# Hybrid decoder block on eight cores: the prefix rows of chunks 18 to 31 transposed by DMA instead of by TensorE and ScalarE

## The chip, the cores and the metric

The kernel runs on the 8 cores of one Trainium2 chip. Each core executes the same program on its own half sequence (4096 of 8192 rows of one of 4 batches); the cores exchange nothing. The metric is the device time of the slowest core in microseconds (us). A run of this kernel can be told from another when they differ by about 2%.

## The reference

One decoder layer with model width 1024. What matters here is the first matrix work, the retention mixer:

```python
h = rmsnorm(x, pre_mix_norm[l])
proj = h @ w_in[l]
q_r, k_r, v_r, g_r, q_s, k_s, v_s, gate_r, gate_s = jnp.split(proj, SPLIT_IDX, axis=-1)
ret = retention_chunkwise(q_r..., k_r..., v_r...)      # chunks of 128 rows
...
kv = jnp.einsum('bnjhd,bnjhe->nbhde', k_dec, v)
def step(s, kv_n):
    return chunk_decay * s + kv_n, s
_, s_prev = lax.scan(step, zeros, kv)
```

Retention carries a state of 128 x 256 for each of 4 heads from chunk to chunk. After the mixer come its output projections, sliding-window attention with its own projection, an output projection with a norm, and an MLP of width 4096 with squared ReLU; all of them are also computed, in later stages that the change leaves alone.

## The kernel before, in words

A core that computes the second half of a sequence needs the retention state at its start. It doesn't get it from the other core but computes it from the 32 chunks of 128 rows before its own (`xprev`; zeros for a core that has the first half, so that all cores do the same work). This is the **prefix stage**, the first 146 us of the program. Then come the first stage (32 own chunks: projections, retention, attention), the second (output projections), the MLP's up and down parts. They follow each other on every engine.

The state is the sum over all prefix rows of (decayed, normed key) x (value), and value = row x weights. So the prefix stage forms N = sum of row x key (1024 x 512, kept in `nt`) and multiplies N by the value weights once at the end (line 745). For each chunk i:

- GpSimd (POOL) loads the rows, two chunks to a transfer, as bf16 into `xb[p % 8]`, p = i // 2 (line 527). The transfer converts from float32, and so runs in GpSimd's own DMA queue (q0 in the profile). GpSimd's order is: loads 4 to 15, and after loads 5, 8, 10, 12 and 14 eight transfers each of weights (lines 532, 554). Before load p it waits for `pe_ptr` (transposes done), and from p = 8 on for `pe_pn`, that is, until the outer products of the chunks that lie in its buffer are done.
- TensorE transposes the chunk: `tr(i)`, 8 matmuls of 128 x 128 against the identity (line 392) into a PSUM bank; ScalarE copies the bank to `pxT[i % 2]` (line 443), and also takes the row sums of squares (line 436).
- TensorE multiplies by the key weights: `keys(i)`, 8 matmuls of 512 columns (line 403). VectorE scales the product by decay and norm (lines 462 to 473) into `pkd`.
- TensorE forms the outer products of four chunks in eight parts (`outer`, line 413: 4 matmuls of 512 columns a part); two parts go with each i, three chunks and more behind. VectorE adds them to `nt` (line 484).
- VectorE centres the value weights (`centre`, lines 493 to 498) at i = 5, 8, ..., 26 and norms own rows (`xs`, line 879) at i = 28 and 30.

TensorE's order is written out in the code: `keys(i)`, `tr(i + 2)`, `outer` twice. SyncE (SP) issues the other transfers through the hardware queue (q1). In the prefix stage these are the float32 key weights, and then for k = 0 to 7 the value weights `wvf` (line 587, 512 KB each), each from k = 2 on only when VectorE has centred k - 2 (`ve_wv`), with the loads of own rows (`xin`, line 1083) ahead of k = 5 and 6. After that it issues DMA transposes: of own normed rows (`xT`, line 1104), of keys (`kdec`, line 1139) and of probabilities (`PTs`, line 1146).

Of the kernel before, what the change touches and what calls it, by code (L numbers as in the profile page):

```python
# [7 lines left out]
BF16 = mybir.dt.bfloat16  # L8
# [6 lines left out]
NX = 32  # L15
# [3 lines left out]
NSF, NSM = 13, 9  # L19
NU = 52  # L20


# [62 lines left out]
def build():  # L85
# [42 lines left out]
    sb = Sb(nc)  # L128
# [48 lines left out]
    bias = sb([128, 8, 256], BF16, "bias")  # L177
    sg = sb.ring(2, [128, 1024], F32, "sg")
    Sbf = sb.ring(2, [128, 1024], BF16, "Sbf")
    qrT = sb.ring(2, [128, 4, 128], BF16, "qrT")  # L180
# [27 lines left out]
    vm = sb.ring(2, [128, 4], F32, "vm")  # L208
    pxT = sb.ring(2, [128, 8, 128], BF16, "pxT")
    assert sb.off <= top  # L210

# [163 lines left out]
    DOWN_COPIES = ((2, 0), (5, 3))  # L375

    def part_at(s):
        return 64 * (s // 2 + 1) if s < 16 else 512 + 16 * ((s - 16) // 2 + 1)
# [5 lines left out]
    def pe_prefix(pe):  # L384
# [11 lines left out]
        def keys(i):  # L396
            pe.wait_ge(ac_pxT, i + 1)
            if i == 0:
                pe.wait_ge(ve_wk, 8)
            if i >= 2:  # L400
                pe.wait_ge(ve_pkd, i - 1)
            for k in range(8):
                ins = pe.matmul(bank[2 + i % 2][:], lhsT=pxT[i % 2][:, k, :], rhs=wk[:, k, :],  # L403
                                start=(k == 0), stop=(k == 7))
            ins.then_inc(pe_pk, 1)
# [13 lines left out]
        for i in range(NX):  # L419
            keys(i)  # L420
            if i + 2 < NX:
                tr(i + 2)
            if i >= 4:
                outer(i // 4 - 1, 2 * (i % 4))
                outer(i // 4 - 1, 2 * (i % 4) + 1)
# [3 lines left out]
    def act_prefix(act):  # L429
        for i in range(NX):  # L430
            act.wait_ge(ld_xp[i // 2 % 8], 16 * (i // 16 + 1))
            if i >= 1:
                act.wait_ge(ac_pss, i)
            if i >= 4:
                act.wait_ge(ve_prd, i - 3)
            act.activation(out=junk[:], in_=xb[i // 2 % 8][:, i % 2, :], func=AF.Square,
                           accum_out=pss[i % 4][:, 0:1]).then_inc(ac_pss, 1)
            act.wait_ge(pe_ptr, i + 1)
            if i >= 2:
                act.wait_ge(pe_pk, i - 1)  # L440
            if i == 20 or i == 24:
                act_squares(act, -1 if i == 20 else 0)
            act.copy(out=pxT[i % 2][:], in_=bankh[i % 2][:, 0:1024].rearrange("p (k t) -> p k t", k=8)
                     ).then_inc(ac_pxT, 1)
# [71 lines left out]
    def pool_prefix(pool):  # L516
# [5 lines left out]
        def load(p):  # L522
            if p >= 8:
                pool.wait_ge(pe_pn, 8 * ((p - 8) // 2 + 1))
                pool.wait_ge(pe_ptr, min(2 * (p - 8) + 2, NX))
                pool.wait_ge(ac_pss, min(2 * (p - 8) + 2, NX))
# [17 lines left out]
        for p in range(4, 16):  # L544
            pool.wait_ge(pe_ptr, 2 * (p - 4) + 1)
            load(p)
# [15 lines left out]
    def sp_prefix(sp):  # L562
# [6 lines left out]

        sp.wait_ge(ve_wk, 8)  # L570
        sp.wait_ge(po_kr, 8)
        for k in range(8):
            if k >= 2:
# [11 lines left out]
            if k == 6:  # L585
                load_rows(sp, 0)
            sp.dma_start(out=wvf[k % 2][:], in_=w_in_d[k * 128:(k + 1) * 128, VR:VR + 1024]).then_inc(ld_wv[k % 2], 16)

    def pe_first(pe):
# [13 lines left out]
        def qr(c):  # L605
            pe.wait_ge(ld_xT[c % 3], xT_at(c))
            if c == 0:
                pe.wait_ge(ld_qr, 128)
                pe.wait_ge(ac_pxT, NX)
            else:  # L610
                pe.wait_ge(ac_v, 2 * c - 1)
# [938 lines left out]
    def pe_up(pe):  # L1550
# [15 lines left out]
        for n in range(NQ):  # L1566
# [3 lines left out]
            if g == 0:  # L1570
                pe.wait_ge(ld_wt[q], 16)
            if q == 0:
# [316 lines left out]
    def pe_down(pe):  # L1889

        def product(g, p, b, first, lhs):
            if g == 0:
                pe.wait_ge(ld_wt[p], 48)
            for k in range(16):
# [270 lines left out]
```

## Time and profile before

| | us |
|---|---|
| three runs | 2005.88, 2010.17, 2065.18 |
| median | 2010.17 |
| profiled execution, its own time | 2002.74 |
| its span, core 7, the slowest | 2001.2 |
| spans of the eight cores | 1991.5 to 2001.2 |
| TensorE busy | 1940.2 (97%) |
| VectorE busy | 1182.2 |
| ScalarE busy | 838.6 |
| GpSimd busy | 786.3 |

The profiled execution's time is its span and 1.5 us around it. A share of the span is an average over stages: only what the prefix stage shows, from 0 to 146 us, bears on what the change touches. In the tables of rows a queue q0 is GpSimd's and q1 is SyncE's; a "DMA share" is the time of all packets over that of 16 engines, and may pass 1, since packets of two queues on one engine overlap in it.

### The profile page before, as it was taken

The numbers are of one execution on the slowest core, as the hardware profiler recorded it, in microseconds if no ns is written. First come the engines' busy times: TensorE is split into PE (matmuls) and PEld (weight loads), VectorE is DVE, ScalarE is ACT, GpSimd is POOL, SyncE is SP. The second block draws the span as 40 slices with busy tenths as digits, with TensorE's granted clock in tenths as the row PEclk, the third lists the DMA queues.
The fourth block names the chain that finished last, engine by engine and source line by source line (L and its number), as shares of the span: only waits on it lengthen the run. The fifth ranks groups of instructions, "written<-read, shape, count | busy, mean of one in ns | idle before, by whom it ended". The sixth has DMA issues, their size and how long they took to land.

```text
span 2001.2 us, 49713 instructions; the slowest of 8 cores (1991.5 to 2001.2 us)
## 1 busy us (share of the span) xinstructions
PE 1940.2 (97%) x16428; PEld 1366.1 (68%) x16428; DVE 1182.2 (59%) x2283; ACT 838.6 (42%) x1820; POOL 786.3 (39%) x1008
## 2 busy tenths in 40 slices
PE   6998999999999999999999999999999999999997
PEld 3556667677777787787877878888888744444443
DVE  4875777777777634444443455666665555555553
ACT  4544555555555423233232336666666511111111
POOL 3403544444442245455522223666663222222221
PEclk9999999999999999999999999999999999999999
DMA  9959898988878996988446547566666874444441
GB/s 173 203 101 164 198 207 196 206 200 199 189 190 157 168 244 171 249 210 205 143 139 170 115 159 242 169 185 185 188 187 197 276 276 169 170 178 169 169 178 64
DMA packets 343578, 368.00 MB, mean 184 GB/s; under 512 B 214816, under 2 KB 269216, under 8 KB 338464
## 3 DMA queue, kind: packets, MB, share of 16 engines
q1 hardware_dynamic: 323712, 324.96, 59.2%
q0 software_dynamic: 15296, 22.55, 8.0%
q10 hardware_dynamic: 4320, 17.30, 2.6%
q8 instruction: 138, 2.26, 0.5%
q14 instruction: 112, 0.92, 0.2%
HBM read 210.87 MB, written 125.83 MB: 168 GB/s over the span
## 4 chain that ended last, share of the span: by engine, by line
PE 81%; DMA 6%; DVE 4%; issue 4%; ACT 3%; SPq 1%; POOL 0%; DVEq 0%; ACTq 0%; POOLq 0%
PE bank L1895 19%; PE bank L1556 12%; PE bank L1217 11%; PE bank L601 10%; PE bank L1210 8%; PE bank L595 7%; PE bank L1272 5%; DMA PTs<-P 2%; PE bank L403 2%; PE bank L413 2%; DMA xb<-xprev 1%; DMA u_s<-uo 1%; DVE uf L1715 1%; ACT P L824 1%; PE bank L720 1%
## 5 line engine op out<-in xcount | busy, mean ns | idle before, releaser
L1556 PE MATMUL bank<-hb,wu 128*128 128x256 bf16 x2560 | 303.7, 272 | 10.7 <-DVE hb L1680 4.6
L1895 PE MATMUL bank<-wv,uc 128*128 128x512 bf16 x1280 | 281.5, 379 | 0.3 <-issue 0.3
L1556 PEld LDWEIGHTS bank<-hb,wu 128*128 128x128 bf16 x2560 | 246.5, 98 | 49.1 <-issue 18.9
L601 PE MATMUL bank<-winA,xT 128*128 128x512 bf16 (+1 forms) x1288 | 247.7, 347 | 1.3 <-issue 1.3
L1217 PE MATMUL bank<-xTg,wg 128*128 128x256 bf16 x2048 | 235.3, 273 | 0.0
L1895 PEld LDWEIGHTS bank<-wv,uc 128*128 128x128 bf16 x1280 | 125.2, 98 | 151.5 <-issue 0.7
L1217 PEld LDWEIGHTS bank<-xTg,wg 128*128 128x128 bf16 x2048 | 200.6, 98 | 27.2
L595 PE MATMUL bank<-xT,winA 128*128 128x128 bf16 x3336 | 202.4, 219 | 1.7 <-DMA xT<-xs 1.7
L595 PEld LDWEIGHTS bank<-xT,winA 128*128 128x128 bf16 x3336 | 189.2, 98 | 9.1 <-issue 1.8
L601 PEld LDWEIGHTS bank<-winA,xT 128*128 128x128 bf16 x1288 | 114.0, 98 | 109.2 <-issue 3.0
L1419 POOL TENSOR_TENSOR mT<-t,t 128x512 bf16<-128x512 f32 x64 | 81.2, 1269 | 193.9 <-DVE t L1378 193.9
L1556 PE MATMUL bank<-hT,wu 128*128 128x256 bf16 x1024 | 132.7, 272 | 1.3 <-ACT ud L1618 1.0
L2037 POOL TENSOR_TENSOR dss<-dss 128x1 f32<-128x1 f32 x32 | 13.5, 423 | 292.6 <-ACT junk L1940 292.6
L824 ACT ACTIVATE P<-bank,nm 128x256 bf16<-128x256 f32 x256 | 105.5, 471 | 47.4 <-DVE nm L918 44.7
L1769 POOL TENSOR_TENSOR uo<-u 128x512 bf16<-128x512 f32 x64 | 68.5, 1070 | 142.8 <-ACT u L1622 142.8
L1210 PE MATMUL bank<-retTg,wro 128*128 128x256 bf16 x1024 | 122.2, 272 | 0.1
L1895 PE MATMUL bank<-wv,uT 128*128 128x512 bf16 x512 | 115.7, 379 | 0.0
L1272 PE MATMUL bank<-wo,mT 128*128 128x512 bf16 x512 | 113.3, 379 | 1.1 <-POOL mT L1419 1.1
L1707 DVE TENSOR_TENSOR ud<-ud,bank 128x512 f32<-128x512 f32 x64 | 44.0, 687 | 115.4 <-ACT ud L1618 95.1
L1375 DVE TENSOR_TENSOR t<-bank,sgr 128x512 f32<-128x512 f32 x64 | 44.2, 691 | 112.6 <-PE bank L1210 112.3
L918 DVE CUSTOM_DVE_ANT_0 bank<-bank,bias,nsink 128x256 f32<-128x256 f32 x256 | 108.7, 487 | 1.6 <-PE bank L691 1.5
L1556 PEld LDWEIGHTS bank<-hT,wu 128*128 128x128 bf16 x1024 | 99.3, 98 | 15.1 <-issue 3.8
(139 smaller groups left out, 3272.1 us busy)
## 6 DMA issues: line engine op xcount, KB each, us to landing
uT<-u_s SPq DMA_DIRECT2D x16, 2048.0 KB, 8.9
u_s<-uo SPq DMA_DIRECT2D x104, 256.0 KB, 3.4
xin<-x SPq DMA_DIRECT2D x32, 512.0 KB, 5.6
xres<-x SPq DMA_DIRECT2D x32, 512.0 KB, 5.6
out<-xres SPq DMA_DIRECT2D x32, 512.0 KB, 3.7
cx<-out SPq DMA_DIRECT2D x16, 1024.0 KB, 4.9
out<-cx SPq DMA_DIRECT2D x32, 512.0 KB, 2.9
wv<-wv_s SPq DMA_DIRECT2D x14, 1024.0 KB, 9.6
```

The source lines that it names most:

```text
L595: ins = pe.matmul(bank[b][:, t * 128:(t + 1) * 128], lhsT=lhs(k), rhs=xT[c % 3][:, k, :], start=(k == 0), stop=(k == 7))
L601: ins = pe.matmul(bank[b][:, off:off + n], lhsT=xT[c % 3][:, k, :], rhs=winA[:, k, c0:c0 + n], start=(k == 0), stop=(k == 7))
L824: ins = act.activation(out=P[:, half, g * 2 + r, :], in_=bank[(6 if half == 0 else 4) + g][:, r * 256:(r + 1) * 256], func=AF.Exp, scale=- ...
L918: dve.tensor_tensor_reduce(out=s, in0=s, in1=bias[:, h, :], scale=1.0, scalar=nsink[:, h:h + 1], op0=ALU.add, op1=ALU.min, accum_out=nm[c ...
L1210: ins = pe.matmul(bank[b][:, t * 256:(t + 1) * 256], lhsT=w[:, k, c0 + t * 128:c0 + (t + 1) * 128], rhs=src[:, k, :], start=(k == 0), stop ...
L1217: ins = pe.matmul(bank[b][:, t * 256:(t + 1) * 256].rearrange("p (c t) -> p c t", c=2), lhsT=wg[:, k, c0 + t * 128:c0 + (t + 1) * 128], rh ...
L1272: ins = pe.matmul(bank[4 + 2 * cc + ct][:], lhsT=mT[g % 2][:, dt, cc * 128:(cc + 1) * 128], rhs=wo[:, dt, ct * 512:(ct + 1) * 512], start= ...
L1375: dve.tensor_tensor(out=t1[n % 2][:], in0=bank[2][:], in1=sgr[n % 2][:], op=ALU.mult).then_inc(ve_t1, 1)
L1419: pool.tensor_tensor(out=mT[g % 2][:, 2 * j:2 * j + 2, :].rearrange("p k t -> p (k t)"), in0=t1[n % 2][:], in1=t2[n % 2][:], op=ALU.add).t ...
L1556: ins = pe.matmul(bank[b][:, t * 256:(t + 1) * 256], lhsT=wu[q][:, p - 1, k, t * 128:(t + 1) * 128], rhs=rhs(k), start=(first and t == 0 a ...
L1769: pool.tensor_tensor(out=uo[n % 3][:, k, k, :], in0=src[n % 2][:], in1=src[n % 2][:], op=ALU.mult).then_inc(po_q, 1)
L1895: ins = pe.matmul(bank[b][:], lhsT=lhs(k // 2, k % 2), rhs=wv[p][k // 8][:, k % 8, :], start=(first and k == 0), stop=(k == 15), skip_grou ...
```

## The change

From chunk `TD` = 18 on, TensorE no longer transposes and ScalarE no longer copies. SyncE issues a DMA transpose for each chunk (`turn`), from `xb` straight to `pxT`, a ring of four now (two more buffers, in the space of `Sbf`, which is not used before the first stage). It needs the chunk's rows (`ld_xp`) and waits for `keys(i - 4)` (`pe_pk`). The completion is counted in `ld_wt[i % 4]`, semaphores of the later stages, whose counts there are raised by what the prefix has added. SyncE's loads of `wvf` are put between the transposes: in one written order, k = 6 behind `turn(20)` and k = 7 behind `turn(23)`. GpSimd's wait for `pe_ptr` ahead of a load becomes one for `ac_pss`, ScalarE's sums of squares.

```diff
+TD = 18
...
+    sbf_at = sb.off
     Sbf = sb.ring(2, [128, 1024], BF16, "Sbf")
...
+    pxT += [sb.at(sbf_at + 2048 * i, [128, 8, 128], BF16, "pxT") for i in range(2)]
...
+    def px_at(i):
+        return 16 * len(range(TD + (i - TD) % 4, i + 1, 4))
...
         def keys(i):
-            pe.wait_ge(ac_pxT, i + 1)
+            if i < TD:
+                pe.wait_ge(ac_pxT, i + 1)
+            else:
+                pe.wait_ge(ld_wt[i % 4], px_at(i))
...
-                ins = pe.matmul(bank[2 + i % 2][:], lhsT=pxT[i % 2][:, k, :], rhs=wk[:, k, :],
+                ins = pe.matmul(bank[2 + i % 2][:], lhsT=pxT[i % 4][:, k, :], rhs=wk[:, k, :],
...
-            if i + 2 < NX:
+            if i + 2 < TD:
                 tr(i + 2)
...
-            act.wait_ge(pe_ptr, i + 1)
-            if i >= 2:
-                act.wait_ge(pe_pk, i - 1)
             if i == 20 or i == 24:
                 act_squares(act, -1 if i == 20 else 0)
-            act.copy(out=pxT[i % 2][:], in_=bankh[i % 2][:, 0:1024].rearrange("p (k t) -> p k t", k=8)
+            if i >= TD:
+                continue
+            act.wait_ge(pe_ptr, i + 1)
+            if i >= 4:
+                act.wait_ge(pe_pk, i - 3)
+            act.copy(out=pxT[i % 4][:], in_=bankh[i % 2][:, 0:1024].rearrange("p (k t) -> p k t", k=8)
...
         for p in range(4, 16):
-            pool.wait_ge(pe_ptr, 2 * (p - 4) + 1)
+            pool.wait_ge(ac_pss, 2 * (p - 4) + 1)
             load(p)
...
-        for k in range(8):
+        def turn(i):
+            sp.wait_ge(ld_xp[i // 2 % 8], 16 * (i // 16 + 1))
+            if i >= 4:
+                sp.wait_ge(pe_pk, i - 3)
+            sp.dma_start_transpose(out=pxT[i % 4][:], in_=xb[i // 2 % 8][:, i % 2, :]).then_inc(ld_wt[i % 4], 16)
+
+        def values(k):
             if k >= 2:
                 sp.wait_ge(ve_wv, k - 1)
...
+        for i in range(2, NX):
+            if i >= TD:
+                turn(i)
+            k = (i - 2) // 3
+            if i % 3 == 2 and k < 8:
+                values(k)
...
-                pe.wait_ge(ac_pxT, NX)
+                pe.wait_ge(ac_pxT, TD)
...
-                pe.wait_ge(ld_wt[q], 16)
+                pe.wait_ge(ld_wt[q], px_all[q] + 16)
...
-                pe.wait_ge(ld_wt[p], 48)
+                pe.wait_ge(ld_wt[p], px_all[p] + 48)
```

What SyncE issues near the end of the prefix stage, before (`wvf` is a value-weight load, `xin` own rows, `xT<-xs` the first transposes of own rows; `ve_wv` counts centred value weights, `ve_xs` normed rows):

```order
L1083 DMA xin_99<-xprev 128x1024 [waits ve_wv]
L587 DMA wvf_146<-w_in 128x1024
L1083 DMA xin_98<-x 128x1024 [waits ve_wv]
L587 DMA wvf_145<-w_in 128x1024
L587 DMA wvf_146<-w_in 128x1024 [waits ve_wv]
L1104 DMA_TRANSPOSE xT_87<-xs_101 128x8x128 [waits ve_xs]
L1104 DMA_TRANSPOSE xT_85<-xs_100 128x8x128 [waits ve_xs]
```

and now (`pxT<-xb` are the new transposes, which wait for rows, `ld_xp`, and for key products, `pe_pk`):

```order
L1109 DMA xin_99<-xprev 128x1024 [waits ve_wv]
L604 DMA wvf_146<-w_in 128x1024
L587 DMA_TRANSPOSE pxT_157<-xb_127 128x8x128 [waits ld_xp1,pe_pk]
L587 DMA_TRANSPOSE pxT_158<-xb_127 128x8x128 [waits ld_xp1,pe_pk]
L587 DMA_TRANSPOSE pxT_155<-xb_128 128x8x128 [waits ld_xp2,pe_pk]
L1109 DMA xin_98<-x 128x1024 [waits ve_wv]
L604 DMA wvf_145<-w_in 128x1024
L587 DMA_TRANSPOSE pxT_156<-xb_128 128x8x128 [waits ld_xp2,pe_pk]
L587 DMA_TRANSPOSE pxT_157<-xb_129 128x8x128 [waits ld_xp3,pe_pk]
L587 DMA_TRANSPOSE pxT_158<-xb_129 128x8x128 [waits ld_xp3,pe_pk]
L604 DMA wvf_146<-w_in 128x1024 [waits ve_wv]
L587 DMA_TRANSPOSE pxT_155<-xb_130 128x8x128 [waits ld_xp4,pe_pk]
```

Three transposes now stand behind the sixth load of `wvf`, and the two last loads of `wvf` and the load of `xin` stand among them; all of this is one queue.

What TensorE does at chunk 16, before (`pxT`-matmuls are the key products, `ident`-matmuls the transposes of chunk 18, `pkd`-matmuls outer products):

```order
L403 MATMUL bank<-wk_134,pxT_155 128x512 [waits ac_pxT,ve_pkd]
L403 MATMUL bank<-wk_134,pxT_155 128x512 x7
L392 MATMUL bank<-ident_43,xb_127 128x128 [waits ld_xp1,ac_pxT]
L392 MATMUL bank<-ident_43,xb_127 128x128 x7
L413 MATMUL bank<-pkd_139,xb_132 128x512 [waits ve_pkd,ve_pn]
L413 MATMUL bank<-pkd_140,xb_132 128x512
L413 MATMUL bank<-pkd_141,xb_133 128x512
L413 MATMUL bank<-pkd_142,xb_133 128x512
L413 MATMUL bank<-pkd_139,xb_132 128x512 [waits ve_pkd,ve_pn]
L413 MATMUL bank<-pkd_140,xb_132 128x512
L413 MATMUL bank<-pkd_141,xb_133 128x512
L413 MATMUL bank<-pkd_142,xb_133 128x512
```

and now:

```order
L414 MATMUL bank<-wk_134,pxT_155 128x512 [waits ac_pxT,ve_pkd]
L414 MATMUL bank<-wk_134,pxT_155 128x512 x7
L424 MATMUL bank<-pkd_139,xb_132 128x512 [waits ve_pkd,ve_pn]
L424 MATMUL bank<-pkd_140,xb_132 128x512
L424 MATMUL bank<-pkd_141,xb_133 128x512
L424 MATMUL bank<-pkd_142,xb_133 128x512
L424 MATMUL bank<-pkd_139,xb_132 128x512 [waits ve_pkd,ve_pn]
L424 MATMUL bank<-pkd_140,xb_132 128x512
L424 MATMUL bank<-pkd_141,xb_133 128x512
L424 MATMUL bank<-pkd_142,xb_133 128x512
```

The transposes have gone from between the key product and the outer products; the rest stands as it did.

## Rows read from the trace of the kernel before

**Rows 1.** The profile's page, first line.

```profile
span 2001.2 us, 49713 instructions; the slowest of 8 cores (1991.5 to 2001.2 us)
```

**Rows 2.** Stretches: us, busy PE to POOL, clock, DMA share, GB/s.

```profile
20.00:116.00 96.00, 95.42 (x590) 49.40 (x589) 74.53 (x165) 55.71 (x83) 35.65 (x63) 1.00 1.08 191
124.00:130.00 6.00, 6.00 (x41) 3.17 (x40) 5.20 (x12) 3.13 (x5) 0.00 (x0) 1.00 0.00 0
180.00:190.00 10.00, 8.11 (x64) 4.50 (x64) 6.63 (x22) 2.84 (x6) 3.07 (x5) 0.83 1.16 206
```

**Rows 3.** ScalarE, 0 to 290 us: count, busy, mean ns, idle.

```profile
L443 ACT COPY pxT<-bank 128x1024 bf16<-128x1024 bf16 x32 | 32.3, 1009 | 39.5 <-PE bank L392 39.1
```

**Rows 4.** TensorE's timeline: start us, us, line, tiles, count, idle.

```profile
88.09 1.89 PE L403 MATMUL bank<-wk,pxT 128*128 128x512 bf16 x8
89.82 0.61 PE L392 MATMUL bank<-ident,xb 128*128 128x128 bf16 x8
90.27 1.89 PE L413 MATMUL bank<-pkd,xb 128*128 128x512 bf16 x8
91.99 1.89 PE L403 MATMUL bank<-wk,pxT 128*128 128x512 bf16 x8
...
107.59 1.89 PE L403 MATMUL bank<-wk,pxT 128*128 128x512 bf16 x8
110.07 0.61 PE L392 MATMUL bank<-ident,xb 128*128 128x128 bf16 x8 [0.58 <-DMA xb<-xprev]
```

**Rows 5.** VectorE's timeline, the same columns.

```profile
88.87 0.69 DVE L473 TENSOR_TENSOR pkd<-bank,pss 128x512 bf16<-128x512 f32 x1 [0.24 <-DVE pss L467]
...
99.81 0.14 DVE L462 TENSOR_SCALAR pss<-pss 128x1 f32<-128x1 f32 x1
...
111.27 0.15 DVE L462 TENSOR_SCALAR pss<-pss 128x1 f32<-128x1 f32 x1
```

**Rows 6.** VectorE's waits, 75 to 124, 124 to 139.3: us, times, longest.

```profile
DVE nt L484 <- PE bank L413: 1.4, 5, 0.6
DVE pkd L473 <- PE bank L403: 0.4, 1, 0.4
...
DVE pkd L473 <- DVE pss L467: 1.2, 5, 0.2
```

**Rows 7.** Chain of waits: start us, us, what.

```profile
139.26 7.07 PE bank L413 x32
```

**Rows 8.** SyncE's timeline: when transfers were issued.

```profile
76.70 0.50 SPq L587 DMA_DIRECT2D wvf<-w_in  x1
...
88.40 11.88 SPq L587 DMA_DIRECT2D wvf<-w_in  x2
```

**Rows 9.** Issued at 76.7 and 97.8 us: us to landing.

```profile
wvf<-w_in SPq DMA_DIRECT2D x1, 512.0 KB, 11.7
...
xb<-xprev POOLq DMA_DIRECT2D x1, 512.0 KB, 26.0
```

**Rows 10.** One DMA transpose alone, 131 to 134 us: share, landing.

```profile
q1 hardware_dynamic: 1056, 0.26, 44.9%
...
xT<-xs SPq DMA_TRANSPOSE x1, 3.1
```

**Rows 11.** Queues, 80 to 86 us: packets, MB, share of 16 engines.

```profile
q1 hardware_dynamic: 268, 1.00, 57.5%
q0 software_dynamic: 356, 0.41, 48.4%
```

**Rows 12.** Queues, 618.5 to 625 us, then 619 to 621.4 us.

```profile
q0 software_dynamic: 384, 0.69, 63.4%
q1 hardware_dynamic: 1577, 0.40, 54.5%
...
q0 software_dynamic: 240, 0.43, 108.4%
```

**Rows 13.** SyncE's timeline at that place.

```profile
618.86 4.78 SPq L1146 DMA_TRANSPOSE PTs<-P  x2
```

More of the change, by code:

```diff
@@ L375, in build @@
     DOWN_COPIES = ((2, 0), (5, 3))
+    def px_at(i):
+        return 16 * len(range(TD + (i - TD) % 4, i + 1, 4))
+    px_all = [px_at(NX - 4 + (i - NX) % 4) for i in range(4)] + [0] * 4
     def part_at(s):
@@ L524, in load @@
                 pool.wait_ge(pe_pn, 8 * ((p - 8) // 2 + 1))
-                pool.wait_ge(pe_ptr, min(2 * (p - 8) + 2, NX))
+                pool.wait_ge(pe_ptr, min(2 * (p - 8) + 2, TD))
                 pool.wait_ge(ac_pss, min(2 * (p - 8) + 2, NX))
@@ L568, in sp_prefix @@
         sp.dma_start(out=nsink[:], in_=sinks_d[0:1, :].partition_broadcast(128)).then_inc(ld_sk, 16)
-        sp.wait_ge(ve_wk, 8)
-        sp.wait_ge(po_kr, 8)
-        for k in range(8):
+        def turn(i):
[4 more added lines that the diff above has]
+        def values(k):
             if k >= 2:
@@ L587, in sp_prefix @@
             sp.dma_start(out=wvf[k % 2][:], in_=w_in_d[k * 128:(k + 1) * 128, VR:VR + 1024]).then_inc(ld_wv[k % 2], 16)
+        sp.wait_ge(ve_wk, 8)
+        sp.wait_ge(po_kr, 8)
+        for i in range(2, NX):
[4 more added lines that the diff above has]
+                values(k)
     def pe_first(pe):
```

## The prediction

> **What bounds the kernel now.** I began with the page's first line [rows 1] and went at once to the stretch the change touches, the prefix stage from 0 to 146 us; all later stages start from its end and are left alone, so a us gained or lost there is a us of the span. There I read the busy time by stretch [rows 2], the timelines of TensorE and VectorE [rows 4, 5], who VectorE waited for [rows 6], and the transfers [rows 8 to 12].
>
> TensorE looks like the bound. Its turn for one chunk, from one key product to the next, is 88.09 to 91.99 us, 3.90 us, without a gap, of which the transposes take 89.82 to 90.27, 0.45 us [rows 4]. But two others run close behind it. VectorE's three-chunk pattern, which has one centring in it, takes 11.46 us from 99.81 to 111.27 [rows 5], 3.82 a chunk; and from 75 to 124 us VectorE waited for TensorE 1.4 + 0.4 = 1.8 us in all, from 124 to 139.3 us never [rows 6]. The 16 DMA engines have a share of 1.08 from 20 to 116 us [rows 2]: they are full, and TensorE already waits for rows once, 0.58 us at 110.07, for chunk 26 [rows 4]. So three resources are within a few per cent of each other. The DMA engines fall idle only after the last rows land: that load is issued at about 97.8 us and takes 26.0 us [rows 9], to 123.8; from 124 to 130 us the share is 0.00 [rows 2]. The stage's last outer products start at 139.26 us [rows 7].
>
> **What goes.** From TensorE 14 times 0.45 = 6.3 us. From ScalarE 14 copies of 1.009 us, 14.1 us [rows 3]; ScalarE waited 39.1 us for the banks before these copies, so this is worth nothing by itself. What TensorE's 6.3 us are worth is capped by VectorE: the transposes gone are those between 78 and 130 us, and there VectorE waited for TensorE 1.8 us [rows 6]. **The gain is at most 1.8 us**, if rows and transposed rows always come in time.
>
> Free of charge: the wait of GpSimd's loads on ScalarE's sums instead of the transposes. The loads from the eighth on are gated by outer products of old chunks and by the queue; sums of chunk 2(p-4) come as early as its transposes did. If that cover went, a load would start later by one sum and one copy, some 2 us. The ring of four lets early copies run sooner, where nobody waits: 0. The raised counts in later stages: 0, as all are reached by 150 us.
>
> **What comes, first term: the DMA engines.** A turned chunk is 128 x 1024 bf16, the size of an `xT` transfer. One such alone keeps the queue busy for 44.9% of 3 us of all 16 engines, **1.35 us**, and lands 3.1 us after its issue [rows 10]. The rows must be in before they can be turned, so in place of TensorE's 0.45 us the full engines get 1.35 us per chunk. Chunks 18 to 29 are turned before the last rows (chunks 30 and 31) have landed: 12 x 1.35 = 16.2 us of work put into a stretch without room. GpSimd's queue was never empty there, so its last load lands at 123.8 + 16.2 = 140.0 us.
>
> Bounds of this term. Below: 0, if transposes pass in time that packets of the other queues leave. Above: from 618.5 to 625 us transposes run beside GpSimd's loads; q1 is busy 54.5% of 6.5 us for 1577 packets where one transposed chunk is 1056 [rows 12, 10], 3.54 x 1056/1577 = 2.37 us a chunk, so 28.4 us for twelve. I take 1.35, as the full engines of the prefix stage lose what a transfer costs alone, and overlapped busy time counts some of it twice.
>
> The Trainium skill, "Advanced Engine Details and Errata", X-Bar Transpose, says that transposing transfers are as fast as plain ones, at 350 to 400 GB/s. The trace doesn't agree: 0.26 MB in 1.35 us [rows 10] are 194 GB/s. By the page's figure a chunk would be an estimated 0.70 us, twelve 8.4 us, and the forecast below 7.8 us lower.
>
> **Second term: from the last rows to the last outer products.** `turn(30)` is issued when they land; with the engines empty by then it lands 3.1 us later [rows 10], at 143.1. Before, tr(30) needed rows only by 125.7. Then come keys(30), two outer parts, keys(31), two outer parts, each 1.73 us (88.09 to 89.82) [rows 4]: 6.9 us, to 150.0. VectorE is idle for us by then and not late. The last 32 outer products start at 150.0 instead of 139.26: **+10.7 us**.
>
> **Third term, which the second swallows:** SyncE's queue is in order. The sixth `wvf` is issued at 76.70 and lands 11.7 us later, at 88.4 [rows 8, 9]. `turn(18)` stands behind it and lands at about 88.4 + 1.35 = 89.8. TensorE wants chunk 18 at 84.19 (88.09 less 3.90) less two transposes, 83.3 [rows 4]: it waits 6.5 us. VectorE scaled chunk 18 only at 88.87 [rows 5], since a centring kept it; now it can at 91.5. So 2.7 us reach VectorE here, some 4 by chunk 20 as its outer sums then follow TensorE, and by 11.46 us for three chunks against TensorE's 11.7 it gets back at most a few tenths. This delays `wvf` 7 (issued at 88.40 + 11.88 - 0.5 = 99.8, on VectorE's centring [rows 8]) to 104, and GpSimd's loads that wait for outer products by 4; the queue in front of them is still full, so the rows don't come later for it. Then chunk 26 waits: rows at 109.9 + 7 x 1.35 = 119.3, turned by about 126 against 115.5 before, less what TensorE saved. All of it is inside the +10.7, as each wait is over before the last rows land. SyncE's issues, 14 of 1.2 us or more (4.78 for two in a crowd [rows 13]), lie in time in which it waits.
>
> **Fourth term, not in the sum:** TensorE will stand idle for some us three times. From 170 to 180 us it was busy 6.38 of 10, and from 180 to 190 the granted clock is 0.83 [rows 2], that is, 3.4 of 10 us at 1.2 GHz instead of 2.4, which costs up to 1.7 us. Once in the last stretch would add 1.7; it goes to the range.
>
> **Sum.** 2002.7 + 10.7 = 2013.4 us for a profiled execution. The profiled execution before is 7.4 below the median of the runs and 3.1 below the lowest. I put the new runs' median the middle of these, 5.3 us, above 2013.4, since the before's highest run pulls its median: **2019 us**.
>
> **Rivals.** (1) *Nothing lost, something gained.* If the plain transfers leave room, term one is 0: rows of chunk 30 at 123.8, turned by 127 to 130, when TensorE wants them (131.74 less up to 6.3). What decides is whether chunk 18 comes by 86 us; if so VectorE sets the pace and the result is -1.8, if it comes at 89.8 the result is about +3. For it: a share over 1 means that packets of two queues overlap, and transposes touch no HBM. Against it: from 80 to 86 us, when 268 packets of q1 pass with a busy share of 57.5%, q0 falls to 48.4% [rows 11], so one queue's time is the other's loss. Time: 2013 - 7 = 2006 to 2011. Chance 0.25, of which the faster half 0.12.
>
> (2) *Transposes starve behind GpSimd's queue.* From 619 to 621.4 us only q0 has packets, 108.4%, though two transposes were issued from 618.86 on [rows 12, 13]; they move when q0 is drained. In the prefix stage q0 isn't drained before chunk 27's rows, since the next load waits for an outer product that itself waits for chunk 19. Then chunk 18 comes at 110 + 3 = 113; the next load goes out at about 120, and q0 (load, eight weights, load) is busy for another 12 us, behind which chunk 24 is turned by 135, against 107.59 before [rows 4]: +27 us, 2035. It decides if a transposing transfer takes over 4 us beside a full q0. For it are these rows; against it, that 384 packets may just have been fetched first, and that plain packets of q1 weren't starved from 80 to 86 us [rows 11]. The Trainium skill, "DMA: Bandwidth & Descriptors", Queues, rings and completion order, says that an engine goes round its queues by whole packets; by that rule a transposing transfer gets a large piece at each turn and doesn't starve. Chance 0.17.
>
> (3) *The first rivals' middle:* transposes cost 2.4 us each in the crowd; 12 x 2.37 = 28.4, so 12.2 more than forecast: 2031. It is the upper end of my forecast rather than a case of its own.
>
> **How the numbers follow.** Forecast, +6 to +17 us: 0.55. Rival 1: 0.25. Rival 2: 0.17. Something else: 0.03. The likeliest gives 2019. The range goes from 2007, inside rival 1, to 2035, the price of rival 2, and leaves out about 2 in 10. No case comes near 2%, 40 us, which is what a measurement of this kernel can tell from no change: within 2% 0.97, slower 0.02, faster 0.01.
>
> **What would show it.** In the changed kernel's profile: the DMA share stays over 1 until about 135 to 140 us instead of 116; the last `xb` lands near 140; TensorE's waits in front of the key products for `pxT` come to some 15 us, the largest at chunks 18, 26 and 30; VectorE has gaps before its scaling; the last outer products start near 150; stages behind are shifted by as much. It is wrong if the last rows land at 124 to 130 us (rival 1), or if no transposing packets are seen while q0 is busy (rival 2).

## The result, and the profile after

The median went from 2011.08 to **2034.16 us**. The ratio of the runs is **1.0126, interval 1.011 to 1.0142**, some 25 us (22 to 28.5) and under 2%. The profiled execution is one of 2034.29 us, against 2002.74 before, which was a quick one: the two differ by 31.5 us, more than the medians. Some executions run with a lower clock on one half of the chip and take longer; the ratios leave them out, which leaves e9 a single run and no ratio, and of e4, profiled in such an execution, only waits and landing times are read. The page's first line answers to [rows 1]:

```profile
span 2032.7 us, 49459 instructions; the slowest of 8 cores (2019.3 to 2032.7 us)
```

TensorE's waits from 60 to 185 us (engine, line, what it waited for: us in all, times, longest), and its timeline (start us, us, line, tiles, count, idle time before), to be held against [rows 4, 7]:

```profile
PE bank L414 <- DMA pxT<-xb: 31.3, 3, 15.7
PE bank L424 <- DVE pkd L486: 1.6, 2, 1.3
```

```profile
80.34 1.89 PE L414 MATMUL bank<-wk,pxT 128*128 128x512 bf16 x8
82.06 1.89 PE L424 MATMUL bank<-pkd,xb 128*128 128x512 bf16 x8
99.65 3.19 PE L414 MATMUL bank<-wk,pxT 128*128 128x512 bf16 x8 [15.70 <-DMA pxT<-xb]
102.68 1.89 PE L424 MATMUL bank<-pkd,xb 128*128 128x512 bf16 x8
110.75 3.57 PE L414 MATMUL bank<-wk,pxT 128*128 128x512 bf16 x8 [6.17 <-DMA pxT<-xb]
114.11 2.82 PE L424 MATMUL bank<-pkd,xb 128*128 128x512 bf16 x8
...
140.19 3.40 PE L414 MATMUL bank<-wk,pxT 128*128 128x512 bf16 x8 [9.45 <-DMA pxT<-xb]
...
171.23 7.07 PE L424 MATMUL bank<-pkd,xb 128*128 128x512 bf16 x32 [1.30 <-DVE pkd L486]
```

The key products of chunks 18, 19 and 24 wait 15.7, 6.2 and 9.5 us for their transposed rows. This is core 6, the slowest; on the eight cores these waits come to 21.7 to 31.3 us, median 27.6. The last 32 outer products start at 171.23 instead of 139.26 us, 32.0 later (on core 7, the core shown of before, at 168.76, 29.5 later; over the eight cores 25 to 32 us later, from 138.2 to 140.5 before to 164.5 to 171.2 now). Why so late is in the SyncE timeline and the transfers. SyncE's timeline:

```profile
77.19 0.46 SPq L604 DMA_DIRECT2D wvf<-w_in  x1
77.80 25.34 SPq L587 DMA_TRANSPOSE pxT<-xb  x3
103.25 0.52 SPq L1109 DMA_DIRECT2D xin<-x  x1
103.81 0.44 SPq L604 DMA_DIRECT2D wvf<-w_in  x1
104.40 13.03 SPq L587 DMA_TRANSPOSE pxT<-xb  x3
124.06 0.33 SPq L604 DMA_DIRECT2D wvf<-w_in  x1
124.55 30.71 SPq L587 DMA_TRANSPOSE pxT<-xb  x8
```

The `wvf` issued at 77.19 us and the transposes whose issue began at 77.80 and 79.69 us (chunks 18 and 19) have these times to landing, against 3.1 us for a transpose alone in [rows 10]:

```profile
wvf<-w_in SPq DMA_DIRECT2D x1, 512.0 KB, 11.4
...
pxT<-xb SPq DMA_TRANSPOSE x1, 21.6
...
pxT<-xb SPq DMA_TRANSPOSE x1, 30.8
```

So `wvf` landed at 88.6 us, chunk 18 at 99.4 and chunk 19 at 110.5. Of the 21.6 us, 10.8 passed before the `wvf` ahead in the same queue had landed and 10.8 behind it; chunk 19 took 11.1 more. TensorE wanted chunk 18 at 83.95 us (99.65 less 15.70).

The queues while TensorE stands, 90 to 104 us, and then 114 to 118 us, when GpSimd's queue is empty (packets, MB, share of 16 engines):

```profile
q0 software_dynamic: 1560, 1.90, 92.0%
q1 hardware_dynamic: 1604, 0.40, 36.2%
...
q1 hardware_dynamic: 2758, 1.30, 114.1%
```

Both queues have work for all of the 14 us, and each gets nearly the same *number* of packets (from 90 to 98 us on all eight cores, within 2%). GpSimd's are 1.2 KB each on average, SyncE's 0.25 KB. A transposed chunk is 1056 packets [rows 10], so 14 us pass one and a half chunks. With the queue to itself SyncE gets 2758 through in 4 us, and from 116 to 118 us, transposes alone, 2194 packets (0.55 MB), that is, 0.96 us for the 1056 packets of a chunk.

GpSimd's timeline shows what the first wait sets off. Its next load was issued at about 92.8 us before; now it stands 34.18 us for an outer product (the first line is of before, the others of now):

```profile
92.84 0.73 POOL L527 DMA_DIRECT2D xb<-xprev  x1 [9.90 <-PE bank L413]
...
82.65 0.78 POOL L540 DMA_DIRECT2D xb<-xprev  x1
117.61 0.73 POOL L540 DMA_DIRECT2D xb<-xprev  x1 [34.18 <-PE bank L424]
118.33 4.28 POOL L545 DMA_DIRECT2D winA<-w_in  x8
122.53 0.79 POOL L540 DMA_DIRECT2D xb<-xprev  x1
```

The stretches (us, busy PE to POOL, clock, DMA share, GB/s) show the same from TensorE's side: 0.35 us of work in 90 to 100 us, and the granted clock at 0.50, its lower level, 1.2 GHz:

```profile
90.00:100.00 10.00, 0.35 (x1) 0.14 (x2) 0.00 (x0) 1.15 (x2) 0.00 (x0) 0.50 1.26 167
...
130.00:140.00 10.00, 0.74 (x4) 0.13 (x2) 5.09 (x10) 2.30 (x4) 0.00 (x0) 0.65 1.20 183
```

**The balance of the 32.0 us:** 31.3 of waits; 5.4 of half clock behind them (groups of 3.19, 3.57, 2.82 and 3.40 us where 1.89 is normal); 1.1 of new waits for VectorE; less 6.3 of transposes gone and some 0.6 us that TensorE waited for rows before. That makes 30.9.

### The profile page after: what moved, and what is told of

It reads as the page before. It is cut to its first block, busy times and chain, and to the rows that moved or that the text cites. A ratio compares the mean times of both kernels' runs of the same rounds, so it can differ in the third digit from the quotient of the medians.

```text
span 2032.7 us, 49459 instructions; the slowest of 8 cores (2019.3 to 2032.7 us)
## 1 busy us (share of the span) xinstructions
PE 1939.4 (95%) x16316; PEld 1361.8 (67%) x16316; DVE 1183.3 (58%) x2283; ACT 824.6 (41%) x1806; POOL 786.1 (39%) x1008
## 4 chain that ended last, share of the span: by engine, by line
PE 78%; DMA 7%; DVE 5%; issue 4%; ACT 3%; SPq 1%; POOL 1%; DVEq 0%; ACTq 0%; POOLq 0%
PE bank L1921 18%; PE bank L1582 12%; PE bank L1243 11%; PE bank L627 9%; PE bank L1236 8%; PE bank L621 6%; PE bank L1298 5%; DMA PTs<-P 3%; DMA pxT<-xb 2%; PE bank L414 2%; PE bank L424 2%; DMA u_s<-uo 1%; ACT P L850 1%; DVE uf L1741 1%; PE bank L746 1%
## 5 line engine op out<-in xcount | busy, mean ns | idle before, releaser
L1582 PE MATMUL bank<-hb,wu 128*128 128x256 bf16 x2560 | 304.3, 273 | 10.8 <-ACT u L1671 4.7
```

Of the source, the lines that this page charges most:

```text
L1582: ins = pe.matmul(bank[b][:, t * 256:(t + 1) * 256], lhsT=wu[q][:, p - 1, k, t * 128:(t + 1) * 128], rhs=rhs(k), start=(first and t == 0 a ...
```

## The experiments

In e1 to e4 and e13 to e16 the kernel before took some 2027 us, on one chip, in e5 to e12 some 2004 us, on another; so ratios to the kernel before of the same session are given, and "end" is a time within a profile. Lines and times are of the slowest core; "over the cores" stands before the median of all eight in the same execution. Within one execution the ends of the cores lie 2 to 9 us apart, so small differences between slowest cores say little.

The theory, after the result: a transposing transfer is many small packets, which beside GpSimd's full queue pass only one for one; the rival theories were engine time (the forecast), the order of SyncE's queue (behind `wvf`), and the transposing itself. Each experiment is an edit of the changed kernel unless it says before. Where the end of the prefix stage is given, it is the start of the last 32 outer products (before 139.26, changed kernel 171.23; over the cores 139.3 and 167.9).

### e1_no_turns

```diff
-            else:
-                pe.wait_ge(ld_wt[i % 4], px_at(i))
...
-            if i >= TD:
-                turn(i)
```

> The changed kernel without its 14 DMA transposes and with nothing in their place: chunks 18 to 31 are multiplied from what the four buffers still hold. It prices the part that was taken away. VectorE sets the pace (my first term): it waited for TensorE only 1.8 us after 75 us, so -0.5 to -2.5 us against the kernel before, ratio 0.9988 to 0.9998, and TensorE now waits for VectorE. TensorE sets the pace: all of 14 x 0.45 = 6.3 us are gained, ratio 0.997. In both cases the other 25 us of the change belong to the transposes.

Measured: ratio 0.9987 (0.9975 to 0.9999), end of stage 137.71. TensorE's waits:

```profile
PE bank L422 <- DVE pkd L484: 2.9, 2, 2.4
```

With transposes free of charge the gain is 1.6 us at the stage's end, over the cores 2.4, and it is VectorE that now makes TensorE wait. That is the cap on what this change could win (by the ratio 0.2 to 5 us). All of the loss belongs to the transposes.

### e2_plain_rows and e3_plain_pieces

e2 moves each chunk by two plain copies of whole rows (2048 and 1536 bytes to a partition, 448 KB in 256 pieces); e3 by plain copies in 256-byte pieces, 1024 to a chunk, like a transpose's.

```diff
-            sp.dma_start_transpose(out=pxT[i % 4][:], in_=xb[...][:, i % 2, :])...
+e2          sp.dma_start(out=pxT[i % 4][:]..., in_=xb[...][:, i % 2, :])...
+e2          sp.dma_start(out=spare[i % 4][:], in_=xb[...][:, i % 2, 0:768])...
+e3          for a in range(2):
+e3              sp.dma_start(out=pxT[i % 4][:, 4 * a:4 * a + 4, :],
+e3                           in_=xb[...][:, i % 2, :].rearrange("p (b a t) -> p a b t", b=4, a=2)[:, a])...
```

> Each DMA transpose is replaced by two plain copies in the same queue at the same place, with the same waits: the chunk's rows straight to the buffer (256 KB, pieces of 2048 bytes), and three quarters of them again to a spare place, so that the bytes and the engines' time come near a transpose's (448 KB in 256 pieces against 256 KB in 1024 pieces). The layout is that of the rows, not the transposed one. Theory A (one for one: the engines serve one 256-byte piece of a transpose for each large packet of GpSimd's queue, so that a transfer of 1024 pieces takes about 10 us beside it): with 16 pieces an engine in place of 64 the waits for the buffers fall from 31 us to 5 or less, ratio to the kernel before 1.000 to 1.004. Theory B (the recorded one: engine time is what is added, 1.35 us a chunk, in a full stretch): about the changed kernel's time, ratio 1.008 or more. Theory C (queue order behind wvf): chunk 18 still comes at about 90 us and the ratio is 1.001 to 1.003.

> Each DMA transpose is replaced by plain copies of the chunk in pieces of 256 bytes, 1024 of them in two transfers, in the same queue at the same place; blocks land in another order and are not transposed. Theory A (number of pieces beside GpSimd's queue): as slow as the transposes, ratio 1.009 to 1.015, waits for the buffers 25 us or more. Theory D (the transposing path itself is slow beside other traffic): as fast as plain rows, ratio under 1.004.

Measured: e2 1.0061 (1.0044 to 1.0079), end 152.48; e3 1.0089 (1.0056 to 1.0123), end 162.13. TensorE's waits in e2, then in e3:

```profile
PE bank L415 <- DMA spare<-xb: 14.1, 2, 8.7
```

```profile
PE bank L414 <- DMA pxT<-xb: 24.4, 4, 13.8
```

and the queues, e3's from 90 to 98 us and e2's from 86 to 92 us:

```profile
q0 software_dynamic: 1130, 1.26, 91.6%
q1 hardware_dynamic: 1147, 0.28, 26.4%
...
q0 software_dynamic: 499, 0.72, 68.6%
q1 hardware_dynamic: 500, 0.81, 41.8%
```

Without any transposing, small pieces go one for one with GpSimd's, and TensorE waits 24.4 us, where the changed kernel has 31.3 (over the cores 23.1 and 27.6; e2 13.6). Whole rows go one for one too, carry 1.75 times the bytes and cost less. Their time on the engines is hardly smaller: 0.418 x 6 x 16 / 500 = 0.08 us a packet, times 256 packets over 16 engines 1.3 us a chunk, against 1.35 of a transpose alone. So the number of packets counts, and not the bytes or the engine time.

I had expected e2's waits to fall to 5 us or less, and they were 14.1. The second copy of chunk 18 in e2 has this time to landing:

```profile
spare<-xb SPq DMA_DIRECT2D x1, 192.0 KB, 13.8
```

Most of it is spent behind the `wvf` in the same queue, which landed at 87.6: from there chunk 18 took 3.9 us with whole rows, some 8.8 with pieces (87.5 to 96.3 in e3) and 10.8 with transposes. TensorE wanted it at 83.0, so of its 8.7 us in e2 some 4.5 are the order of the queue. The transposes are dearer than e3 by 7 us of waits and 9 us of stage, over the cores by 4.5 and 5.9. The intervals of the two ratios overlap, so this is shown by the traces alone.

### e4_td24 and e5_td30

```diff
-TD = 18
+TD = 24    (e4)
+TD = 30    (e5)
```

> TD = 24: eight chunks, 24 to 31, are turned by DMA instead of 14. Theory A: GpSimd's queue is full until about 124 us; chunk 24 is turned behind the last wvf (landing at about 108), one for one, so not before about 116 against 107.6, chunk 25 not before 124, and then the queue is empty and all others are quick: +10 to +16 us, ratio 1.005 to 1.008. Theory B: six transposes before the last rows, 6 x 1.35 = 8.1 us less the 5.7 us that the end has to spare: +2 to +3 us, ratio 1.001.

> TD = 30: only chunks 30 and 31 are turned by DMA, after the last rows have landed at 124 us and both queues are empty. A transpose then lands in 3 to 4 us, before TensorE wants the chunk (131.6). One for one and engine time both say no loss: ratio 0.9990 to 1.0005. If a fixed cost of turning rows that have just landed is the cause, 1.001 to 1.002.

Measured: e4 1.0061 (1.0038 to 1.0083). It has one wait for rows, at chunk 24 (119.14 us), behind a transpose that landed 18.4 us after its issue:

```profile
PE bank L414 <- DMA pxT<-xb: 12.2, 1, 12.2
```

e5 0.9987 (0.9964 to 1.001), end 139.51, no wait for `pxT`, its two transposes landing in 3.1 and 3.9 us. Eight chunks cost half of what fourteen do, two cost nothing. The cost isn't so much per chunk: it is one long wait for each time the transposes meet GpSimd's queue full. Where that queue is empty, they are free and, as the cap says, worth nothing that can be measured.

### e6_gr_late and e7_td24_gr_late

GpSimd's sixteen transfers of gate weights go behind the key products of chunk 28. e7 is the same with `TD` = 24.

```diff
-            if p == 12:
-                weights(ld_gr, GR, GR + 512)
-            if p == 14:
-                weights(ld_gr, GR + 512, GR + 1024)
+        pool.wait_ge(pe_pk, 29)
+        weights(ld_gr, GR, GR + 512)
+        weights(ld_gr, GR + 512, GR + 1024)
...
-pe.wait_ge(ld_gr, 128)
+pe.wait_ge(ld_gr, 256)
```

> The changed kernel with GpSimd's 16 loads of gate weights (2 MB, 2048 packets of 1024 bytes) taken from between the last row loads and issued after the key products of chunk 28. Nothing is left out. One for one: GpSimd's queue now runs dry near 95 us, and from there a transpose is quick; chunk 18 still comes behind wvf at about 94, chunk 24 some us late: +8 to +13 us, ratio 1.004 to 1.0065. Queue order alone: nothing changes, 1.0126. Engine time: 12.5 us of work leave the stretch, ratio 1.003 to 1.006.

> TD = 24 with the gate weights issued after chunk 28: the same eight DMA transposes as in the run with TD = 24, which gave 1.0061, in a stretch in which GpSimd's queue has only the last two row loads left. Nothing is left out. Full queue as the cause: chunk 24 is turned in 4 to 6 us behind the last wvf, and nothing waits: ratio 0.998 to 1.001, the whole loss of 12 us gone. Engine time or queue order: 1.003 or more stays.

Measured: e6 1.0093 (1.0067 to 1.0119), end 158.52; e7 1.0071 (1.0058 to 1.0084), end 150.38. TensorE's waits in e7:

```profile
PE bank L414 <- DVE pkd L486: 4.4, 1, 4.4
PE bank L414 <- DMA pxT<-xb: 3.6, 1, 3.6
```

With the weights out of the way chunk 24's wait falls from 12.2 to 3.6 us, and in e6 the waits of chunks 19 and 24 are gone; chunk 18, which meets the loads issued before 83 us, still waits 16.6. That is the same place and the same transfer, slow or quick by what stands in GpSimd's queue. But a new wait for VectorE (4.4) ate the gain in e7.

### e8_before_gr_late

The same move of the gate weights in the kernel before, to price the move itself.

> The kernel before with the gate weights issued after the key products of chunk 28: a control for the moved loads by themselves. The only wait of TensorE for rows, 0.58 us at chunk 26, goes, and VectorE sets the pace: 0.9985 to 1.0002. If the later loads are missed where the gate products start, it is slower by the wait that shows there.

Measured: 1.0021 (1.0009 to 1.0033), end 144.57. GpSimd's timeline, and VectorE's:

```profile
124.99 8.52 POOL L532 DMA_DIRECT2D winA<-w_in  x16 [29.87 <-PE bank L403]
133.59 0.23 POOL L1003 TENSOR_SCALAR fss<-fss 128x1 f32<-128x1 f32 x1
```

```profile
134.65 1.28 DVE L878 SCALAR_TENSOR_TENSOR xs<-xin,fss,gpre 128x1024 bf16<-128x1024 f32 x1 [6.66 <-POOL fss L1005]
```

My edit had a cost of its own. GpSimd issues for 8.5 us, and behind that stand the roots for own rows that VectorE needs. VectorE waits 6.66 us for them, and its chunk work stands behind. The ratios of e6, e7, e10 and e11 hold this too.

### e9_no_wvf, e10_no_wvf_gr_late and e12_plain_rows_no_wvf

The last three loads of `wvf` and the waits for them are left out (the weights are then wrong): is it SyncE's queue? e9 is the changed kernel without them, e10 is e6, e12 is e2.

```diff
-            sp.dma_start(out=wvf[k % 2][:], ...)
+            if k < 5:
+                sp.dma_start(out=wvf[k % 2][:], ...)
```

> The changed kernel without the last three loads of wvf (k = 5, 6, 7; the centrings use what the two buffers hold), so that no 512 KB load stands ahead of a transpose in SyncE's queue; the loads of own rows stay. Two causes are now on the table. Queue order: transposes of chunks 18 and 24 stand behind a wvf, the second one behind one that SyncE can't issue before VectorE's centring of i = 20; if that is all, the ratio to the kernel before falls to 1.000 to 1.003. One for one: beside GpSimd's full queue a transpose of 1024 small pieces takes 8 us or more and VectorE's 3.8 us a chunk can't be held, whatever is ahead; then chunk 18 comes some 9 us sooner (waits of 5 to 7 us instead of 15.7 there), but chunks 19 to 23 come 8 us apart: ratio 1.007 to 1.011.

> Both together: gate weights late, and the last three wvf loads left out. If these two, queue order and the full queue of GpSimd, are the whole of the loss, then only chunk 18 or 19 is a few us late: ratio 1.000 to 1.003. If something of the transposes themselves costs (their engine time, the issue time at SyncE), 1.004 or more stays.

> Plain copies of whole rows in place of the transposes (256 KB, and 192 KB to a spare place), and the last three wvf loads left out; GpSimd's queue as full as in the changed kernel. The same without wvf but with transposes gave some 1.011. Size of the pieces as the cause: 16 pieces an engine pass GpSimd's queue one for one in some 3 us, chunk 18 is ready at about 86 us instead of 96, and the later ones in time: ratio 1.000 to 1.004. Engine time, or anything that a full GpSimd queue does to every transfer of SyncE's, big pieces too: 1.006 or more.

Measured: e9, waits 23.2 us instead of 31.3 (chunk 18's product at 96.38 instead of 99.65), end 164.32, and a run of 2025.39 us where the kernel before had a median of 2003.82. e10 1.0112 (1.0045 to 1.0179), wait 15.5 instead of 16.6, end 157.44. e12 1.0029 (1.0014 to 1.0044), waits 9.5 instead of 14.1, end 147.56. The order of the queue is real. Over the cores, leaving out `wvf` takes off 5.0 us of waits with whole rows (e2 to e12), 4.7 with transposes beside full weights (a `wvf` stood before chunk 24's, too) and 1.0 in e10. It isn't the main cause: with no `wvf` ahead of it, the transpose of chunk 18 in e10 landed 21.6 us after its issue. But these runs don't clear the queue, as I had put it for e9: the load of own rows (`xin`, also 512 KB) still stands ahead of chunk 18. In e10 it landed at 83.7 us, 8.0 after its issue, and chunk 18 took another 14.4; in e9 it landed at 86.8, and chunk 18 took another 9.4. No run takes `xin` away, so no run shows what the whole order of the queue is worth at chunk 18.

### e11_qs_gr_late

e6 with the eight transfers of q_s weights (after load 10) moved too, and all of these behind chunk 24.

```diff
-            if p == 10:
-                for k in range(8):
-                    pool.dma_start(out=winA[:, k, QS:QS + 512], ...).then_inc(ld_qs, 16)
-        pool.wait_ge(pe_pk, 29)
+        pool.wait_ge(pe_pk, 25)
+        for k in range(8):
+            pool.dma_start(out=winA[:, k, QS:QS + 512], ...).then_inc(ld_qs, 16)
```

> The changed kernel, TD = 18, with GpSimd's 8 loads of q_s weights taken out of the prefix stage's middle too, beside the 16 of gate weights; all 24 are issued after the key products of chunk 24. Nothing is left out. Full queue of GpSimd as the cause: with neither set ahead, only row loads stand in that queue when chunk 18 is to be turned, and it is empty by about 85 us; the wait at chunk 18, 16.6 us with the gate weights alone moved, falls to the 6 us that the wvf ahead of it costs or less; ratio 1.000 to 1.004. Any cause in the transposes themselves or in SyncE's order of wvf and turns: the ratio stays at the 1.009 of the run with the gate weights moved.

Measured: 1.0059 (1.0037 to 1.0081), waits 13.2, two of them, the longest 10.5. Chunk 18's wait falls from 16.6 to 10.5 with eight transfers fewer ahead of it, not to nothing. Behind the `wvf`, which landed at 88.6 us in both, chunk 18 now takes 5.9 us instead of 11.0.

### e13_before_gr_late_roots and e14_td24_gr_late_roots

e8 and e7 with the fault mended: the roots stand ahead of the late weights.

```diff
+        pool_root(pool, -1)
+        pool_root(pool, 0)
         pool.wait_ge(pe_pk, 29)
...
-        pool_root(pool, -1)
-        pool_root(pool, 0)
```

> The kernel before, gate weights issued after the key products of chunk 28, but with GpSimd's two roots for the first own rows put ahead of that wait. In the control with the gate weights moved alone, VectorE's norming of own rows waited for those roots behind 8.5 us of issuing, and the last outer products began 5.3 us late (ratio 1.0021); with the roots ahead that is gone: ratio 0.999 to 1.0005. If the late weights themselves were the cost, 1.002 stays.

> TD = 24, gate weights late, roots ahead: the eight transposes of the run that gave 1.0061, beside a GpSimd queue that holds only two row loads, and without the fault of the moved roots. Full queue as the cause: only the 3 to 4 us that chunk 24 is late, with the half clock behind it, are left at most: ratio 0.9995 to 1.0025. Engine time or queue order: 1.004 or more.

Measured: e13 1.0002 (0.9987 to 1.0017), end 138.45: the move costs nothing now, and the wait for VectorE is gone. e14 1.0033 (1.0014 to 1.0052), end 140.99, one wait of 2.98 us at chunk 24, a landing of 9.4 us. Against its control e13 the stage ends 2.5 us later, over the cores 0.7. The ratio says some 6 (2 to 11). Part of the rest is that the slowest of eight cores is taken: on the average of the cores e14 is 4.4 us longer than e13. What remains of the difference is open.

### e15_td18_qs_gr_late_roots and e16_td18_all_late_no_wvf

e15 is e11 with the roots ahead and the weights behind chunk 28; e16 is e15 without the last three `wvf`, so that only GpSimd's row loads, and `xin` until 83.9 us, are left beside the transposes.

> TD = 18, q_s and gate weights late (after chunk 28), roots ahead. Nothing left out. The same with the roots behind gave 1.0059, of which some 0.002 were the roots: 1.003 to 1.005 expected, the wait at chunk 18 of some 10 us behind wvf and a rest of GpSimd's queue being what is left.

> The same without the last three loads of wvf (the centrings use what the buffers hold). Queue order and full queue together as the whole cause: the wait at chunk 18 falls to 5 us or less, ratio 0.9995 to 1.002. If queue order is worth nothing, it stays where the run with wvf is.

Measured: e15 1.0067 (1.0045 to 1.0088), wait 10.4, end 147.65; e16 1.0046 (1.0017 to 1.0075), wait 13.1, end 149.41. TensorE's waits in e16, and its queues from 80 to 90 and from 100 to 104 us:

```profile
PE bank L414 <- DMA pxT<-xb: 13.1, 1, 13.1
PE bank L620 <- DMA xT<-xs: 4.7, 1, 4.7
```

```profile
q1 hardware_dynamic: 726, 0.23, 92.4%
q0 software_dynamic: 187, 0.36, 53.2%
...
q1 hardware_dynamic: 1992, 0.52, 108.6%
```

On this core, number 7, I expected the wait to nearly go, and it didn't. From 80 to 90 us the queues do *not* go one for one: q0 gets 187 packets through, q1 726, and a packet of q1 takes 0.924 x 10 x 16 / 726 = 0.20 us of an engine, six times that of 100 to 104 us (1.086 x 4 x 16 / 1992 = 0.035) and ten times that of [rows 10] (0.449 x 3 x 16 / 1056 = 0.020). Here both kinds crawl while transposes and converting loads of rows are under way together. So turn-taking isn't all of it.

The other cores run the same program in the same execution, and on some of them it isn't so. On core 1 the two queues passed 2533 and 544 packets in the same 10 us, at 0.05 us for one of q1, and TensorE waited 3.7 us in all; on cores 2 and 6 it waited 4.5 and 5.5, on cores 0, 3 and 7, all with 0.16 to 0.20 us a packet, 13.1 to 14.5. So what I had expected of queue order and full queue together, 5 us or less, came on two cores and nearly on a third, and was missed where the queues crawled. Over the cores the wait is 9.4 us (e15: 9.8, from 8.8 to 11.0).

The crawl goes with the transposing. In e3, plain pieces of the same 256 bytes beside GpSimd's queue took 0.029 to 0.030 us each from 90 to 98 us on all eight cores, and never over 0.032 in any stretch of 2 us; a transpose's took 0.039 to 0.054 in the changed kernel from 90 to 98 us. By what mechanism, and why on one core and not on another (they issue the transpose of chunk 18 between 75.8 and 78.4 us), these traces don't show; that the pieces of a transpose wait for one another across engines would be a guess.

## Why the prediction was wrong

The range's upper end just reached the median, but the forecast was 9 us and the change some 25.

- **What goes, at most 1.8 us: nearly right.** e1 gives 1.6 us at the stage's end, over the cores 2.4, and VectorE as the one waited for; its ratio, 0.2 to 5 us, is too wide to fix the cap by itself.
- **First term, 1.35 us of engine time a chunk: this step failed.** I priced a transpose by what it *occupies* when alone [rows 10], with 2.37 us as the upper bound [rows 12], where the kernel pays for how *long* it takes to land beside a full queue, since only four chunks of ring lie between issue and use. With one packet of q0 (0.920 x 14 x 16 / 1560 = 0.13 us of an engine) and one of its own (0.05) for each of the 66 packets that an engine has of a chunk, it is an estimated 12 us a chunk: behind the `wvf` 10.8 and 11.1 were measured for chunks 18 and 19. The DMA engines' total work was not the matter: e2 asks as much of them as transposes do and has less than half the waits. The share that I had named as a sign, near or over 1 until 140 us, was there all the same (0.98 to 1.30 from 80 to 140 us), while the queues moved as little as 130 GB/s. The 1.35 us were too much even for a queue by itself, which passed a chunk's packets in 0.96 us. The last rows landed at 139.3, the 140.0 that I had forecast, but by chance: their load was issued at 122.53, not 97.8, since TensorE's outer products were late, and took 16.8 us, not 26.0.
- **Second term, rows to the end, +10.7: wrong in its cause.** Chunk 30 waited for nothing. From 140.19 us TensorE ran nearly without a gap at its own pace to 171.23; the loss was made at chunks 18, 19 and 24.
- **Third term, behind `wvf`: mechanism right, size off.** It is a good part of what is left with whole rows: 4.5 of 8.7 us at chunk 18 in e2, and some 5 of all 14 went with the `wvf` in e12. But of "turn(18) lands at 89.8, TensorE waits 6.5" the second half was 15.7, as it landed at 99.4. And the claim that late outer products delay no rows, "the queue in front of them is still full", fell: by 114 us q0 was empty. The late loads and weights then filled it again from 120 us, just when chunk 24 was to be transposed, and its transpose also stood behind a `wvf` that VectorE released only at 124.06. That the late loads brought on this third wait is read from the timelines; no run holds them in place.
- **Fourth term, half clock: under-sized.** I put up to 1.7 us, once, outside the sum. The four long groups lost 1.30 + 1.68 + 0.93 + 1.51 = 5.4 us, after waits of 6 to 16 us.
- **Rival 2, +27 us at 0.17, was the nearest.** It had its condition (over 4 us beside a full q0: 11 measured behind the `wvf`), its second load at about 120 (117.61), chunk 24 turned by 135 (139.9) and nearly the price. Its mechanism, nothing until q0 is drained, was too strong: chunk 18 came at 99.4 us, not 113, with q0 at 92%. I had rated it low by the row of plain packets [rows 11], 268 against 356, which was nearly one for one already: those were large packets (1.00 MB in 268).
- **The rules.** From 90 to 104 us small and large packets passed 1604 to 1560. The page "DMA: Bandwidth & Descriptors" of the Trainium skill, Queues, rings and completion order, has engines go round by whole packets, which I read as a large piece for the transpose at each turn; the trace doesn't bear out that reading. By the 350 to 400 GB/s of the Trainium skill, "Advanced Engine Details and Errata", X-Bar Transpose, the forecast would have been 7.8 us lower, still further off. The trace doesn't agree with that rate either way: 0.55 MB in 2 us, 116 to 118 us, are some 275 GB/s.

**Still open:** why both queues crawl on some cores of e16; by what mechanism a transpose's packets take longer than plain pieces of the same number and size; what `xin` ahead of chunk 18 is worth; what is left of e14's difference. No version here beats the kernel before by more than its interval except e1, which leaves the transposes out.

## What to carry to other kernels

Price a transfer that others wait for by its landing time beside the traffic of that very stretch, and count packets, not bytes: that two busy queues get through nearly the same number of packets could be read from the rows before any change. Take off first what stands ahead in the same queue: it was half of the landing time of chunk 18. Before moving work to a queue, look for a loop: here late products held back GpSimd's next loads, which filled its queue again when chunk 24 was to be transposed. And if the resource relieved isn't the only bound (VectorE was within 1.8 us), the most that can be won should be set against the worst landing time first.

## What the runs showed of the hardware

- Packets of two busy queues passed about one for one, whatever their size (1604 to 1560 for a transpose's; in e3 1147 to 1130 for pieces of 0.25 KB; in e2 500 to 499 for 1.6 KB). In e16 it was 726 to 187 on the slowest core, and both slowed together.
- A packet of a transpose took 0.02 us of an engine in quiet, 0.05 beside GpSimd's loads of rows and weights (changed kernel, 90 to 104 us), and beside loads of rows alone (e16, 80 to 90 us) 0.05 on some cores and 0.20 on others; a plain piece of the same size took 0.03 (e3).
- A transpose of 256 KB landed 3.1 us after its issue in quiet. Beside GpSimd's loads chunk 18 took 10.8 us behind the transfer ahead of it, 21.6 from its issue. Own rows' transposes show it too: with weights moved beside them, TensorE waited 4.5 and 4.7 us for `xT` in e15 and e16.
- After a wait of 6 to 16 us the next eight matmuls of 512 columns took 3.19 to 3.57 us instead of 1.89, that is, half clock (0.50 granted from 90 to 100 us) held on into the work; with the group behind it that cost 1.3 to 2.6 us a wait. Shorter waits could do it too: 3.17 us after one of 2.98 us (e14), 3.37 after one of 2.54 (e12), but 1.89 after one of 2.51 (e3).
- Sixteen transfers issued in a row kept GpSimd for 8.5 us; two small instructions behind them were what VectorE waited for, 6.66 us (e8).
